# LayerNorm statistics and rows loaded in two halves, and the attention items spread unevenly, in a hybrid encoder on eight cores

## The chip, the cores and the metric

The program runs on the 8 cores of one Trainium2 chip. Every core runs the same instructions on its own 1024 prompt frames and one sample sequence, and no core waits for another. The metric is the device time of the slowest core, in microseconds (us). PE is TensorE, DVE is VectorE, ACT is ScalarE, POOL is GpSimd; SP (SyncE) issues DMAs.

## The reference, cut to what matters

Four layers, each with three head groups that read one projection `z = h @ w_in`:

```python
u = a_val * sigmoid(a_glu)
c = causal_dwconv(concat([conv_left, u]), conv_w, conv_b)          # width 31, 512 channels
c = silu(layer_norm(c, conv_ln_g, conv_ln_b))                      # over the 512 channels of a frame
y_a = (c @ w_pw + b_pw) * silu(a_gate)                             # group A
y_b = sliding_window_attention(bq, bk, bv, sinks, bias) * silu(b_gate)   # group B, 64-frame blocks
y_c = memory_attention(cq, mem_k, mem_v) * silu(c_gate)            # group C
x = x + concat([y_a, y_b, y_c]) @ w_out
```

Each layer begins with an RMSNorm of x; one more follows the last layer. The change touches `layer_norm` and the places at which group B's blocks are worked on.

## The kernel before, in words

All engines walk one list, `plan`, made by `make_plan`. The projections and the output are PE's backbone: `("p", l, m, i)` is the projection of 128 output columns m for frame tile i of layer l (16 matmuls of 300 to 512 columns), `("mkv", l, k)` a memory projection, `("o", l, m, i)` an output tile. They are laid end to end on a time axis that counts these tiles alone, in us of the planner. All other work is given a due time on that axis, the list is sorted by it, and each engine takes from it, in that order, what is its own. So a due time fixes only the order of the instructions in each queue; when they run is set by semaphores. An engine's queue is strictly in order: an instruction that waits holds all that stand behind it.

The events that matter here, in the order of a layer:

- Query and key projections (m 12 to 21), then the memory query and the `mkv` tiles, then the convolution's inputs (m 4 to 7 and 0 to 3), the gates of A and C (m 8 to 11, 34 to 37), the gates of B (m 22 to 29, four m at a time for each of three tiles), then `o`.
- Group B's attention in *items*, one for each 64-frame block: `S` (four groups of four matmuls), DVE's maximum, ACT's exponentials, `D1` and `D2` (sums, normalisation), `T` (a transpose of the probabilities by DMA, issued by SP), `AV`. P and PT, the tiles of an item, are double buffered. Items are spread at an even pitch from the end of the query projections to the second tile of the B gates: 23, 21, 19 and 17 items in the four layers, 11.2 to 11.4 planner us apart. Memory attention (`MS`, `MT`, `MA`) is spread beside the convolution and the A and C gates.
- The convolution: after the last tile of each channel chunk c, SP stores u to DRAM (`CW`) and loads it in another layout (`CR`); PE's `CV` follows at 7.5 planner us from that tile. DVE writes the result to `cst`, SP stores it to the DRAM tensor `cd`, and PE sums values and squares (`Sp`).
- LayerNorm: the sums become mean times rstd, and rstd, for every frame, in `lst` (8 partitions); `Lb` stores them to the DRAM tensor `ld`. Then for each quarter k of the frames: `LR` (SP) loads x from `cd` (four DMAs, one for each 128 channels) and the two statistics rows from `ld`, each broadcast to 128 partitions; `L1` (DVE) multiplies and subtracts; `LT` (ACT's tanh and affine, then DVE) makes swish; `PW` (PE, then DVE) is the pointwise projection. There is one set of buffers, so `LR` of a quarter waits until `LT` of the quarter before it is done (`cbb_set`).
- The frames of the last quarter are not contiguous: the 16 sample frames lie four columns behind the others. In the kernel before, `LR` of k = 3 therefore issues two DMAs where the other quarters issue one, the second of them with rows of two elements (8 bytes), for x and for the statistics alike.

The first five loads of x for the output (`ol`) stand just before `o` in the plan. Weights go through a ring of six slots that POOL's queue fills.

Of the kernel before, what the change touches and what calls it, by code (L numbers as in the profile page):

```python
# [6 lines left out]
F32 = mybir.dt.float32  # L7
# [6 lines left out]
L = 4  # L14
# [276 lines left out]
def make_plan():  # L291
# [40 lines left out]
    for l in range(L):  # L332
# [141 lines left out]
def build_body(nc, es):  # L474
# [21 lines left out]
    ld = [nc.dram_tensor("ld%d" % l, [16 * (conv_len(l) - 8)], F32).ap() for l in range(L)]  # L496
# [94 lines left out]

    def ln_width(l, k):
        return (conv_len(l) - 10) // 4 + (2 if k == 3 else 0)

    def lnx_of(l, k):
        w = ln_width(l, k)
        return at(za, 11072, 32 * w, F32).rearrange("p (c h t) -> p c h t", c=4, h=8)

    def cbb_of(l, k):
        w = ln_width(l, k)  # L600
        return at(za, 16960, 32 * w, BF16).rearrange("p (c t) -> p c t", c=4)

    def rows_of_ln(l, k):
        w = ln_width(l, k)
        return at(za, 19904, 16 * w, F32).rearrange("p (k h t) -> p k h t", k=2, h=8)
# [16 lines left out]
    ls_ln = sem("ls_ln"); ls_rs = sem("ls_rs"); ls_mr = sem("ls_mr"); ld_st = sem("ld_st"); ln_land = sem("ln_land")  # L622
# [77 lines left out]
    with nc.Block() as block:  # L700

        @block.gpsimd
        def _(e):
# [4 lines left out]
            for ev in plan:  # L708
# [19 lines left out]
                elif kind == "small":  # L728
                    l = ev[1]
                    if l > 0:  # L730
                        e.wait_ge(toe_set, 16 * l)
                        full(e, ("AV", l - 1, "s"))
                        e.wait_ge(ln_sub, 4 * l)
# [23 lines left out]
                elif kind == "wp":  # L757
# [3 lines left out]
                    e.dma_start(out=wpw, in_=w_pw_d[l].rearrange("p (m f) -> p m f", m=4)).then_inc(wpw_land, 16)  # L761
                elif kind == "Sa":
# [17 lines left out]
        def _(e):  # L780
            e.dma_start(out=par[0][:], in_=par_d[0]).then_inc(par_land, 16)
            e.dma_start(out=fpar[:], in_=fpar_d).then_inc(fpar_land, 16)
            for ev in plan:
# [87 lines left out]
                elif kind == "Lb":  # L871
                    l = ev[1]
                    n = conv_len(l) - 4
                    e.wait_ge(ls_mr, l + 1)
                    w = ln_width(l, 0)
                    for k in range(4):
                        e.dma_start(out=ld[l][16 * w * k:16 * w * k + 16 * w].rearrange("(k h t) -> h k t", k=2, h=8), in_=lst[:, :, w * k:w * k + w]).then_inc(ld_st, 16)
                    e.dma_start(out=ld[l][64 * w:64 * w + 32].rearrange("(k h t) -> h k t", k=2, h=8), in_=lst[:, :, n - 2:n]).then_inc(ld_st, 16)
                elif kind == "LR":
                    _, l, k = ev  # L880
                    n = conv_len(l) - 4
                    if k == 0:
                        full(e, ("LS", l))
                        e.wait_ge(u_st[0], 32 * (l + 1))
                        e.wait_ge(u_st[1], 32 * (l + 1))
# [3 lines left out]
                        full(e, ("MA", l, "s"))  # L889
                        e.wait_ge(ld_st, 80 * (l + 1))  # L890
                    else:
                        e.wait_ge(cbb_set, 16 * l + 4 * k)
                    w = ln_width(l, 0)
                    src = cd[l].rearrange("(c p h) t -> p c h t", c=4, h=8)
# [767 lines left out]
```

## Time and profile before

| | |
|---|---|
| median of 3 runs | 2842.14 us (2813.95 to 2845.69) |
| the profiled execution | 2823.83 us |
| its slowest core (core 5) | span 2822.3 us |
| its fastest core (core 3) | span 2709.6 us |
| PE busy on core 5 | 2325.7 us, 82% of the span |
| DVE, ACT, POOL busy | 1290.3, 1021.7, 272.9 us |
| granted TensorE clock, core 5 | 0.928 of full speed |

How to read it: the span is from the first to the last instruction of a core; the profiled execution's own time is 1.5 us over the span of its slowest core. Busy shares are means over stages with different limits, so the views below go stage by stage. "Idle before" is the time in which an engine stood still ahead of an instruction, and the name behind `<-` is what ended it.

### The profile page before, as it was taken

Reading aid. Unit: us, or ns where it says so; the run is one execution under the profiler, and the core shown is the slowest. Engines: PE = TensorE matmul, PEld = TensorE weight load, DVE = VectorE, ACT = ScalarE, POOL = GpSimd, SP = SyncE. Lnnn points to the kernel's source line nnn. Section 1 sums busy time; section 2 is a strip of 40 time slices with the busy share of each in tenths; the row PEclk is TensorE's granted clock in tenths of the full one; section 3 lists DMA queues with packets and bytes.
Section 4 is the critical chain, followed back from the end, with each engine's and each line's share of the span. In section 5 each row is a group of like instructions: output and inputs, shape, how many; then the busy total and the mean of one; then the engine's idle time right before and its main releaser. Section 6 shows DMA issues by size and latency. Waiting matters only on the chain.

```text
span 2822.3 us, 47372 instructions; the slowest of 8 cores (2709.6 to 2822.3 us)
## 1 busy us (share of the span) xinstructions
PE 2325.7 (82%) x15104; PEld 1341.1 (48%) x15104; DVE 1290.3 (46%) x2907; ACT 1021.7 (36%) x2966; POOL 272.9 (10%) x414
## 2 busy tenths in 40 slices
PE   4898987848999988868399999978499878877596
PEld 3454543414545555534155555544255555544364
DVE  5333764523353347645234435755234424755335
ACT  6443444312332444433134244443134233433133
POOL 1000110000002001100000200100000300100003
PEclk9999998979999999989699999999799999989798
DMA  8467565443765676655187677754377587654375
GB/s 232 89 95 106 107 112 83 68 69 69 202 179 102 102 120 110 103 78 77 25 196 191 131 118 125 122 93 75 54 178 196 113 97 122 119 95 69 70 153 162
DMA packets 415376, 325.06 MB, mean 115 GB/s; under 512 B 301472, under 2 KB 364320, under 8 KB 412576
## 3 DMA queue, kind: packets, MB, share of 16 engines
q0 software_dynamic: 40672, 136.38, 31.3%
q1 hardware_dynamic: 374464, 185.65, 29.1%
q8 instruction: 129, 2.11, 0.3%
q14 instruction: 111, 0.91, 0.1%
HBM read 355.67 MB, written 61.81 MB: 148 GB/s over the span
## 4 chain that ended last, share of the span: by engine, by line
PE 54%; DMA 15%; DVE 11%; ACT 8%; issue 7%; SPq 4%; DVEq 0%; POOL 0%; ACTq 0%; POOLq 0%
PE ps L981 27%; PE ps L1148 9%; PE ps L1153 9%; DMA za<-ld 6%; DMA hx<-hx 4%; DMA ud<-za 2%; ACT hx L1247 2%; SPq L897 2%; DVE hx L1550 2%; DVE negm L1529 2%; ACT th L1305 1%; DMA za<-ud 1%; PE ps L1107 1%; PE ps L1132 1%; PE ps L1041 1%
## 5 line engine op out<-in xcount | busy, mean ns | idle before, releaser
L981 PE MATMUL ps<-hx,ring 128*128 128x512 bf16 (+9 forms) x7328 | 1391.4, 348 | 97.2 <-DVE gt L1447 69.0
L981 PEld LDWEIGHTS ps<-hx,ring 128*128 128x128 bf16 x7328 | 718.5, 100 | 678.0 <-issue 158.0
L1247 ACT ACTIVATE hx<-ps,negm 128x192 bf16<-128x192 f32 x608 | 250.1, 417 | 471.1 <-DVE negm L1529 470.9
L1148 PE MATMUL ps<-gy,ring 128*128 128x448 bf16 (+4 forms) x1536 | 306.5, 334 | 0.0
L1153 PE MATMUL ps<-gy,ring 128*128 128x512 bf16 (+6 forms) x1536 | 300.3, 337 | 1.8 <-DVE gt L1447 1.8
L1529 DVE TENSOR_REDUCE negm<-ps 128x2 f32<-128x386 f32 (+1 forms) x308 | 168.9, 551 | 200.0 <-PE ps L1048 199.8
L1641 DVE TENSOR_TENSOR za<-ps,za 128x512 f32<-128x512 f32 (+6 forms) x192 | 112.3, 585 | 306.3 <-PE ps L1153 302.4
L1148 PEld LDWEIGHTS ps<-gy,ring 128*128 128x128 bf16 x1536 | 148.0, 97 | 116.3
L1153 PEld LDWEIGHTS ps<-gy,ring 128*128 128x128 bf16 x1536 | 143.6, 98 | 117.1 <-issue 5.6
L1320 ACT ACTIVATE hx<-za,par 128x448 bf16<-128x448 f32 (+4 forms) x144 | 94.2, 654 | 275.8 <-DVE za L1641 275.8
L1225 ACT ACTIVATE th<-ps 128x512 f32<-128x512 f32 (+6 forms) x192 | 97.7, 510 | 246.3 <-PE ps L981 244.8
L719 POOL DMA_DIRECT2D ring<-w_in_r x151 | 81.2, 539 | 1092.3 <-PE ps L981 877.7
L1132 PE MATMUL ps<-za,zb 128*128 128x352 bf16 (+7 forms) x256 | 54.0, 359 | 157.0 <-DVE za L1622 145.6
L1447 DVE SCALAR_TENSOR_TENSOR gt<-th,ps 128x320 bf16<-128x320 f32 (+6 forms) x144 | 83.5, 580 | 197.8 <-ACT th L1225 197.7
L1041 PE MATMUL ps<-biasP_s,identb 128*128 128x386 bf16 x304 | 101.6, 334 | 57.1 <-ACT hx L1247 54.4
L1550 DVE TENSOR_SCALAR hx<-hx,rec 128x192 bf16<-128x192 bf16 (+1 forms) x616 | 117.9, 265 | 9.5 <-DVE rec L1544 0.7
L1247 ACT ACTIVATION_READ_ACCUMULATOR hx<-ps,negm 128x1 f32 x608 | 120.2, 198 | 0.0
L1209 ACT ACTIVATE gy<-ps 128x448 bf16<-128x448 f32 (+4 forms) x96 | 48.7, 508 | 175.6 <-PE ps L981 175.5
L1132 PEld LDWEIGHTS ps<-za,zb 128*128 128x128 bf16 x256 | 26.8, 112 | 178.9 <-issue 166.1
L1650 DVE TENSOR_TENSOR za<-za 128x320 f32<-128x320 f32 (+6 forms) x180 | 108.2, 601 | 5.0 <-ACT za L1331 4.6
L1276 ACT ACTIVATE zb<-ps,mneg 128x256 bf16<-128x256 f32 (+1 forms) x168 | 78.0, 471 | 83.1 <-DVE mneg L1557 83.0
L1613 DVE TENSOR_TENSOR za<-za 128x1408 f32<-128x1408 f32 (+7 forms) x16 | 23.0, 1437 | 181.1 <-DMA za<-ld 181.1
(180 smaller groups left out, 2513.9 us busy)
## 6 DMA issues: line engine op xcount, KB each, us to landing
ring<-w_in_r POOLq DMA_DIRECT2D x152, 512.0 KB, 7.0
ring<-w_out_r POOLq DMA_DIRECT2D x64, 512.0 KB, 6.5
ring<-w_mkv_r POOLq DMA_DIRECT2D x32, 512.0 KB, 7.4
xscr<-za SPq DMA_DIRECT2D x48, 256.0 KB, 3.0
xscr<-za SPq DMA_DIRECT2D x48, 232.0 KB, 6.6
za<-xb SPq DMA_DIRECT2D x8, 1024.0 KB, 12.9
za<-xscr SPq DMA_DIRECT2D x32, 256.0 KB, 6.3
za<-xscr SPq DMA_DIRECT2D x32, 232.0 KB, 5.0
```

The source lines that it names most:

```text
L981: mm = e.matmul(ps[:, 0:n], lhsT=wt[:, 128 * k:128 * k + 128], rhs=hT[:, k, t0:t0 + n], start=k == 0, stop=k == KC - 1)
L1041: e.matmul(ps[:, 0:386], lhsT=identb[:], rhs=biasP[:, j, :], start=True, stop=False)
L1132: mm = e.matmul(ps[:, 0:n2], lhsT=wpw[:, m, 128 * c:128 * c + 128], rhs=cbb_of(l, k)[:, c, :], start=c == 0, stop=c == 3)
L1148: e.matmul(ps[:, 0:nm], lhsT=w, rhs=y, start=False, stop=False)
L1153: mm = e.matmul(ps[:, 0:n], lhsT=w, rhs=y, start=k == 0, stop=k == KC - 1)
L1225: e.activation(out=t[:, 0:n], in_=ps[:, 0:n], func=AF.Tanh, scale=0.5).then_inc(th_set, 1)
L1247: x = e.activation(out=P[b][:, o:o + 192], in_=ps[:, 1 + 192 * kv:193 + 192 * kv], func=AF.Exp, bias=negm[b][:, q:q + 1], scale=1.0, accum ...
L1320: e.activation(out=hT[:, m, t0:t0 + n], in_=x[:, 0:n], func=AF.Copy, scale=par[(l + 1) % 2][:, m:m + 1])
L1529: e.tensor_reduce(out=m, in_=sc, axis=AX, op=ALU.max, negate=True).then_inc(s_max, 1)
L1550: x = e.tensor_scalar(out=p, in0=p, scalar1=rec[a % 2][:, q:q + 1], scalar2=None, op0=ALU.mult)
L1641: e.tensor_tensor(out=x[:, 0:n], in0=ps[:, 0:n], in1=x[:, 0:n], op=ALU.add).then_inc(ps_done(ev), 1)
L1650: e.tensor_tensor(out=acc[:, a0:a0 + n], in0=acc[:, a0:a0 + n], in1=sqt[r % 2][:, 0:n], op=ALU.add).then_inc(acc_add, 1)
```

## The change

There are three edits.

1. **Halves for quarters.** x of a half (two quarters) is loaded by four DMAs (event `LR`, now with a half and a chunk), each with a semaphore of its own, into a buffer of 12032 bytes a partition at the start of `za`. The four columns ahead of the sample frames are loaded too and computed on, and left out again by `PW`, which for k = 3 evacuates two pieces. So nothing has rows of two elements any longer. `L1` is done for each half and chunk (8 pairs of DVE instructions in a layer, on half the width, where there were 4 pairs). The loads of the second half wait, chunk by chunk, for `LT` of k = 1, and stand in the plan 30 planner us ahead of their `L1`. `cbb` (the input of `PW`) is double buffered. The loads of the first half stand 0.5 planner us after the sums (`LS`) and no longer behind the store of the statistics.
2. **Statistics.** They are stored by two DMAs, so that each half lies in DRAM in one piece, and loaded by one broadcast for each half (128 rows of 5632 and 6016 bytes in layer 0; new event `Lr`). Store and load are issued by POOL, in the queue that also loads the weights.
3. **Items.** `item_time` spreads them at half the rate from the start of the convolution's inputs (`tc`) to 20 planner us past their end (`tv`), and closer elsewhere: 9.05, 9.10, 9.16 and 8.93 planner us in the four layers, and twice that beside the convolution.

The first five loads of `ol` now wait for the last `LT` of the layer, since the x buffer lies where they land.

```diff
-        pitch = (te - ts) / len(seg)
+        tc, tv = start[("p", l, 4, 0)], end[("p", l, 3, 2)] + 20.0
+        work = [tc - ts, 0.5 * (tv - tc), te - tv]
+        def item_time(x):
+            w = x * sum(work) / len(seg)
+            if w < work[0]:
+                return ts + w
+            if w < work[0] + work[1]:
+                return tc + 2.0 * (w - work[0])
+            return tv + w - work[0] - work[1]
...
-            ta = ts + a * pitch
+            ta = item_time(a)
+            pitch = item_time(a + 1) - ta
...
-        at(tl + 6.0, "Lb", l)
-        tn = tl + 7.0
-        te = start[("o", l, 0, 0)] - 8.0
-        pitch = min((te - (tn + 22)) / 3, 24.0)
+        at(tl + 4.0, "Lb", l)
+        for c in range(4):
+            at(tl + 0.5 + 0.01 * c, "LR", l, 0, c)
+        at(tl + 4.1, "Lr", l, 0)
+        tn = tl + 13.0
+        f = min((start[("o", l, 0, 0)] - 8.0 - tn) / 86.0, 1.0)
+        t_of = [tn + 4.0, tn + 4.0 + 16.0 * f, tn + 56.0 * f, tn + 72.0 * f]
+        for c in range(4):
+            at(tn + 1.5 * c, "L1", l, 0, c)
+            at(t_of[1] + 5.0 + 0.01 * c, "LR", l, 1, c)
+            at(tn + 51.0 * f + 1.5 * c, "L1", l, 1, c)
+        at(t_of[1] + 5.1, "Lr", l, 1)
         for k in range(4):
-            t = tn + k * pitch
-            at(t, "LR", l, k)
-            at(t + 8.0, "L1", l, k)
             for c in range(4):
-                at(t + 11.5 + 1.2 * c, "LT", l, k, c)
-                at(max(t + 18.0, end[("p", l, 11, 2)] + 1.0) + 1.2 * c, "PW", l, k, c)
+                at(t_of[k] + 1.2 * c, "LT", l, k, c)
+                at(max(t_of[k] + 6.5, end[("p", l, 11, 2)] + 1.0) + 1.2 * c, "PW", l, k, c)
...
+                elif kind == "Lr":
+                    _, l, hf = ev
+                    w = 2 * quarter(l)
+                    if hf == 0:
+                        full(e, ("LS", l))
+                        e.wait_ge(u_st[0], 32 * (l + 1))
+                        e.wait_ge(u_st[1], 32 * (l + 1))
+                        e.wait_ge(ld_st, 32 * (l + 1))
+                        src = ld[l][0:16 * w]
+                    else:
+                        e.wait_ge(ln_sub, 8 * l + 4)
+                        src = ld[l][16 * w:16 * (conv_len(l) - 4)]
+                    e.dma_start(out=rows_of_ln(l, hf), in_=src.unsqueeze(0).to_broadcast([128, 16 * half_width(l, hf)])).then_inc(lr_land, 16)
...
-                    for c in range(4):
-                        e.dma_start(out=lnx_of(l, k)[:, c, :, 0:w], in_=src[:, c, :, w * k:w * k + w]).then_inc(ln_land, 16)
-                        if k == 3:
-                            e.dma_start(out=lnx_of(l, k)[:, c, :, w:w + 2], in_=src[:, c, :, n - 2:n]).then_inc(ln_land, 16)
-                    for r in range(2):
-                        e.dma_start(out=rows_of_ln(l, k)[:, r, :, 0:w], in_=stat[r].unsqueeze(0).to_broadcast([128, 8, w])).then_inc(ln_land, 16)
-                        if k == 3:
-                            tail = ld[l][64 * w + 16 * r:64 * w + 16 * r + 16].rearrange("(h t) -> h t", h=8)
-                            e.dma_start(out=rows_of_ln(l, k)[:, r, :, w:w + 2], in_=tail.unsqueeze(0).to_broadcast([128, 8, 2])).then_inc(ln_land, 16)
+                    elif hf == 1:
+                        e.wait_ge(cbb_set, 16 * l + 5 + c)
+                    w = 2 * quarter(l)
+                    src = cd[l].rearrange("(c p h) t -> p c h t", c=4, h=8)[:, c, :, w * hf:w * hf + half_width(l, hf)]
+                    e.dma_start(out=lnx_of(l, hf)[:, c], in_=src).then_inc(lx_land[c], 16)
```

SP's queue in layer 0, before, from the last transposes ahead of LayerNorm to the first loads for the output (`hx<-hx` is an item's transpose, `zb<-zb` one of memory attention; 182 frames a row, 44 in a quarter):

```order
L828 DMA_TRANSPOSE zb<-zb 128x8x128
L877 DMA ld<-lst 8x2x44 x4
L878 DMA ld<-lst 8x2x2
L897 DMA za<-cd 128x8x44 x4
L901 DMA za<-ld 128x352 x2
L819 DMA_TRANSPOSE hx<-hx 128x12x128 x2
...
L897 DMA za<-cd 128x8x44
L899 DMA za<-cd 128x8x2
...
L901 DMA za<-ld 128x8x44
L904 DMA za<-ld 128x8x2
...
L919 DMA za<-xT 128x448
```

The same stretch of SP's queue now:

```order
L913 DMA cd<-cst 128x2x182
L926 DMA za<-cd 128x8x88 x4
L872 DMA_TRANSPOSE zb<-zb 128x8x128
L863 DMA_TRANSPOSE hx<-hx 128x12x128 x4
L926 DMA za<-cd 128x8x94 x4
L863 DMA_TRANSPOSE hx<-hx 128x12x128 x4
L939 DMA za<-xT 128x448
```

SP has eight loads of x in place of 16 and four of 8-byte rows, and none of the statistics. Those now stand in POOL's queue of layer 0, between weight loads:

```order
L743 DMA ring<-w_in_r 128x2048
L791 DMA ld<-lst 8x2x88
L792 DMA ld<-lst 8x2x94
L805 DMA za<-ld 128x1408
L743 DMA ring<-w_in_r 128x2048
L785 DMA zb<-w_pw_r 128x2048
L743 DMA ring<-w_in_r 128x2048 x3
L805 DMA za<-ld 128x1504
L743 DMA ring<-w_in_r 128x2048 x4
```

Ahead of the second line POOL waits for `lst`, ahead of the fourth for the landing of the store. DVE's queue in layer 0, before, where the last quarter begins among the gates of B (L1447 and L1462 are one gate tile, L1613 and L1615 are `L1`):

```order
L1447 SCALAR_TENSOR_TENSOR gt<-th,ps 128x464
L1462 TENSOR_TENSOR gy<-gt,gy 128x7x64
L1465 TENSOR_TENSOR gy<-gt,gy 128x16
L1613 TENSOR_TENSOR za<-za 128x1472
L1615 TENSOR_TENSOR za<-za 128x1472
```

And now, where the second half begins (L1467 and L1482 are a gate tile, L1549 an item's maximum, L1634 and L1636 are `L1`):

```order
L1467 SCALAR_TENSOR_TENSOR gt<-th,ps 128x448
L1482 TENSOR_TENSOR gy<-gt,gy 128x7x64
L1549 TENSOR_REDUCE negm<-ps 128x2
L1634 TENSOR_TENSOR za<-za 128x752
L1636 TENSOR_TENSOR za<-za 128x752
L1467 SCALAR_TENSOR_TENSOR gt<-th,ps 128x448
```

The one wide pair has become narrow pairs with gate tiles between them, one tile of the B gates earlier.

## Rows read from the trace of the kernel before

**Rows 1.** All cores: span and mean granted TensorE clock; fastest and slowest.

```profile
core 3: 2709.6 us, clock 0.944
...
core 5: 2822.3 us, clock 0.928
```

**Rows 2.** Waits on core 5, whole span: total us, times, longest.

```profile
DVE za L1613 <- DMA za<-ld: 181.1, 8, 43.7
...
PE ps L1132 <- DVE za L1622: 145.6, 16, 41.7
...
PE ps L981 <- DVE gt L1447: 69.0, 5, 41.2
...
PE ps L1067 <- DMA hx<-hx: 62.3, 11, 13.4
...
PE ps L1041 <- ACT hx L1247: 54.4, 25, 17.6
```

**Rows 3.** The chain that ended last: start, us; first and last of four.

```profile
584.82 47.08 DMA za<-ld
...
2627.21 28.87 DMA za<-ld
```

**Rows 4.** DVE's timeline, layer 0, last quarter: start, us, instruction, idle before.

```profile
631.99 1.69 DVE L1613 TENSOR_TENSOR za<-za 128x1472 f32<-128x1472 f32 x1 [36.96 <-DMA za<-ld]
```

**Rows 5.** PE's timeline beside it.

```profile
644.04 1.39 PE L1132 MATMUL ps<-za,zb 128*128 128x368 bf16 x4 [41.68 <-DVE za L1622]
```

**Rows 6.** The last statistics load (L904): who waited for it, total us, times.

```profile
  DVE za L1613: 144.3, 4
```

**Rows 7.** Windows from the second B tile's start to the last gate, four layers.

```profile
586.60:685.80 99.20, 56.23 (x274) 27.23 (x273) 25.92 (x49) 14.16 (x24) 3.69 (x7) 0.79 0.26 47
...
sum 371.90, PE 212.54 PEld 114.39 DVE 112.06 ACT 63.99 POOL 14.77; mean PE 53.13 PEld 28.60 DVE 28.02 ACT 16.00 POOL 3.69
```

**Rows 8.** DMA issues: line, count, KB each, median us to landing.

```profile
za<-cd SPq DMA_DIRECT2D x16, 176.0 KB, 4.7
...
za<-ld SPq DMA_DIRECT2D x8, 176.0 KB, 6.7
...
za<-cd SPq DMA_DIRECT2D x16, 8.0 KB, 4.2
...
kzs<-ckT POOLq DMA_DIRECT2D x8, 16.0 KB, 8.1
...
za<-ld SPq DMA_DIRECT2D x8, 8.0 KB, 27.5
```

**Rows 9.** Core 3: what ended DVE's idle time before L1613.

```profile
  DMA za<-ld: 97.8, 8
```

**Rows 10.** Windows of the first B tile, where quarter k = 2 runs, four layers.

```profile
sum 146.60, PE 113.18 PEld 62.40 DVE 76.51 ACT 52.90 POOL 1.24; mean PE 28.30 PEld 15.60 DVE 19.13 ACT 13.22 POOL 0.31
```

**Rows 11.** DVE's timeline, layer 0, the first quarter's first instruction.

```profile
471.22 1.62 DVE L1613 TENSOR_TENSOR za<-za 128x1408 f32<-128x1408 f32 x1 [10.51 <-DMA za<-ld]
```

**Rows 12.** SP's timeline in that stretch: start, us of issue.

```profile
448.95 1.94 SPq L877 DMA_DIRECT2D ld<-lst  x4
...
459.30 4.41 SPq L901 DMA_DIRECT2D za<-ld  x2
463.86 26.17 SPq L819 DMA_TRANSPOSE hx<-hx  x2
```

**Rows 13.** PE's timeline: one `AV`, then one of four `S` groups.

```profile
472.88 0.58 PE L1067 MATMUL ps<-hx 128*128 128x512 bf16 x1 [7.41 <-DMA hx<-hx]
...
474.11 5.24 PE L981 MATMUL ps<-hx,ring 128*128 128x464 bf16 x16
479.18 0.33 PE L1041 MATMUL ps<-biasP_s,identb 128*128 128x386 bf16 x1
...
479.46 0.22 PE L1048 MATMUL ps<-hx,gy 128*128 128x128 bf16 x1
```

**Rows 14.** Waits of PE on core 5, whole span.

```profile
PE ps L1107 <- DMA za<-ud: 22.7, 9, 5.1
```

More of the change, by code:

```diff
@@ L495, in build_body @@
     cd = [nc.dram_tensor("cd%d" % l, [4096, conv_len(l) - 4], F32).ap() for l in range(L)]
-    ld = [nc.dram_tensor("ld%d" % l, [16 * (conv_len(l) - 8)], F32).ap() for l in range(L)]
+    ld = [nc.dram_tensor("ld%d" % l, [16 * (conv_len(l) - 4)], F32).ap() for l in range(L)]
     def sb(name, shape, dt):
@@ L761, in _ @@
                     e.dma_start(out=wpw, in_=w_pw_d[l].rearrange("p (m f) -> p m f", m=4)).then_inc(wpw_land, 16)
+                elif kind == "Lb":
+                    l = ev[1]
+                    n = conv_len(l) - 4
+                    e.wait_ge(ls_mr, l + 1)
+                    w = 2 * quarter(l)
+                    e.dma_start(out=ld[l][0:16 * w].rearrange("(k h t) -> h k t", k=2, h=8), in_=lst[:, :, 0:w]).then_inc(ld_st, 16)
+                    e.dma_start(out=ld[l][16 * w:16 * n].rearrange("(k h t) -> h k t", k=2, h=8), in_=lst[:, :, w:n]).then_inc(ld_st, 16)
+                elif kind == "Lr":
[11 more added lines that the diff above has]
+                    e.dma_start(out=rows_of_ln(l, hf), in_=src.unsqueeze(0).to_broadcast([128, 16 * half_width(l, hf)])).then_inc(lr_land, 16)
                 elif kind == "Sa":
@@ L870, in _ @@
                                 in_=cst[r % 2][:, 0:2 * n].rearrange("p (g t) -> p g t", g=2)).then_inc(cst_st[r % 2], 16)
[L871 to L878, printed above, removed]
                 elif kind == "LR":
-                    _, l, k = ev
-                    n = conv_len(l) - 4
-                    if k == 0:
+                    _, l, hf, c = ev
+                    if hf == 0 and c == 0:
                         full(e, ("LS", l))
-                        e.wait_ge(u_st[0], 32 * (l + 1))
-                        e.wait_ge(u_st[1], 32 * (l + 1))
                         last = r_no[("CV", l, 15)] + 1
@@ L911, in _ @@
                     if n_in == 0:
-                        full(e, ("CV", l, 15))
-                    if n_in == 5:
                         e.wait_ge(cbb_set, 16 * (l + 1))
@@ L1592, in _ @@
                     if l > 0:
-                        e.wait_ge(ld_st, 80 * l)
+                        e.wait_ge(ld_st, 32 * l)
                     ps = full(e, ev)
@@ L1618, in _ @@
                     w = ln_width(l, k)
-                    if c == 0 and k > 0:
-                        full(e, ("PW", l, k - 1, 3))
+                    if c == 0 and k >= 2:
+                        full(e, ("PW", l, k - 2, 3))
                     e.wait_ge(ln_v, lt_no[ev] + 1)
                     e.scalar_tensor_tensor(out=cbb_of(l, k)[:, c, :].rearrange("p (t h) -> p t h", h=8), in0=th[th_no[ev] % 2][:, 0:8 * w].rearrange("p (h t) -> p t h", h=8),
-                                           scalar=1.0, in1=lnx_of(l, k)[:, c].rearrange("p h t -> p t h"), op0=ALU.add, op1=ALU.mult).then_inc(cbb_set, 1)
+                                           scalar=1.0, in1=lnq_of(l, k)[:, c].rearrange("p h t -> p t h"), op0=ALU.add, op1=ALU.mult).then_inc(cbb_set, 1)
                 elif kind == "PW":
                     _, l, k, m = ev
-                    n = 8 * ln_width(l, k)
+                    n = 8 * quarter(l)
                     bh = der[l % 2][:, 16 + m:17 + m]
```

65 lines of the change are left out of this document (35 added, 30 removed).

## The prediction

> **What bounds the kernel now.** I read the cores first, then who waits for whom, then the chain, then windows by stage. PE is busy for 2325.7 of the slowest core's 2822.3 us, so the question is what ends the other 497. The waits put DVE's L1613, the first instruction of `L1`, behind the statistics' load for 181.1 us, and PE behind DVE's `LT` (L1622) and behind DVE's gate evacuation (L1447) for 145.6 and 69.0 us [rows 2]. The reader is to see that these are one thing. The chain has four long pieces on that load, one in each layer, of 47 down to 29 us [rows 3]. In layer 0 DVE stands still for 36.96 us ahead of L1613 [rows 4], and PE, with its PSUM banks full and `PW` waiting, for 41.68 us [rows 5]. DVE waits for the very last DMA of k = 3 in all four layers, 144.3 us together [rows 6]. The windows around these four stalls are 371.9 us long and hold 212.5 us of PE work, which leaves **159.4 us of PE idle** [rows 7].
>
> Why is that load slow? The four kinds of LayerNorm load separate it [rows 8]. Rows of 8 bytes from `cd` land in 4.2 us, rows of 176 bytes in 4.7, the statistics for k < 3 and their main part for k = 3 together in 6.7; only the 8-byte rows of the *broadcast* take 27.5 us at the median, and 47.1 at worst, as the chain shows. So it isn't the small row alone but 1024 small reads of the same few bytes, by all cores at once. The cores confirm that this is where they differ: core 3, at 2709.6 us [rows 1], waited 97.8 us for these loads [rows 9] where core 5 waited 181.1 [rows 2]; that difference, 83 us, is most of the 113 us between them.
>
> At this point the Trainium skill has a rule that would place the fault elsewhere: "DMA: Bandwidth & Descriptors", Specifications, says that transfers need pieces of at least 512 bytes for line rate, and that below it the engine reads, modifies and writes. By that the new x rows of 352 bytes would stay slow; the two `cd` lines of [rows 8] show no such cost at 8 or 176 bytes, so I follow the trace.
>
> **The last quarter.** The change has no 8-byte rows, one broadcast of 128 long rows for a half, and issues the second half's loads about 30 planner us ahead of its `L1` (20 in layer 3, where the plan is squeezed), with PE work of the items on top. Even the 27.5 us of the worst kind would be nearly covered. What stays is what a quarter costs when its loads are there: the chain ACT, DVE, PE through `LT`. The first B tile, where k = 2 ran without waiting, shows it: 146.6 us long, 113.2 busy, 33.4 idle in four layers, 8.4 in each [rows 10]. So 159.4 becomes 33.4: **-126**.
>
> **The first quarter.** DVE's other waits for the load are 181.1 - 144.3 = 36.8 us, 10.5 of them in layer 0 [rows 2, 6, 11]. There SP issued the store of the statistics at 448.95, then four loads of x, the broadcasts only at 459.30, and `L1` began at 471.22 [rows 11, 12]: a chain of 22 us. Now x is loaded ahead of the statistics, and after the store only one broadcast follows. Its price isn't in the trace. It has 128 rows of 5632 bytes, 704 KB against 176 KB for a quarter's row. From below it is the 6.7 us of a quarter's row. From above, if all that this takes over the 4.2 us of the smallest load goes by bytes read from one place, it is 4.2 + 4 x 2.5 = 14 us [rows 8]. I take 10, midway. The store through POOL: 4 us as the smallest load, at worst the 8.1 of a small POOL load [rows 8]. So the chain is 4 + 10 = 14 us, between 11 and 22, where it was 22. But `L1` now also stands one tile, some 4 us, earlier in DVE's queue. DVE's wait in layer 0 goes from 10.5 to 10.5 - 8 + 4 = 6.5, and the four together by the same share from 36.8 to about 22, with bounds of 8 and 60: **-15**, between -29 and +23. Queued behind the waiting `L1` are the gate evacuations, and PE waits for those after two tiles, so I let PE have all of it. On POOL the weights stand behind the waits for `lst` and for the store, but each is loaded five tiles ahead, about 16 us, twice the slower POOL load of [rows 8]; I put that at nothing, and the projection weights of `PW`, one place further back, too.
>
> The same page of the Trainium skill ("Issuing engine by pattern") gives simple loads to SP and says that its path is generally the faster. By its fit for POOL's path, 2.0 us plus the bytes over 436 KB a us, the broadcast would take 3.7 us, an estimate from that page; with it the first quarters' wait would nearly vanish, and the sum would be some 20 us lower.
>
> **Transposes behind LayerNorm's loads.** On SP a transpose stood behind the six loads: at 463.86 it was issued right after them, and PE waited 7.41 us for it [rows 12, 13]. That is one of eleven waits for `T`, 62.3 us in all [rows 2], and there are four such places in the program, one in each layer. Fewer and earlier loads free SP: **-10**, a little more than this one wait, between 0 and 4 x 7.4 = 30.
>
> **The items.** Nothing is removed, only moved: of 80, about 20 instead of 32 lie beside the convolution, 60 instead of 48 elsewhere. An item is PE's time too: `AV` is 1.23 us, one `S` group 0.50, so 3.2 together [rows 13]. Two effects oppose each other. Where items are dense, more PE work lies between an item's `T` and its `AV` and covers more of the transpose; PE's waits for ACT's exponentials, 54.4 us [rows 2], lie partly beside the convolution, where `MS` shares the two banks, and fall there. Beside the convolution cover is lost: between the last input tile and `CV`, which waits for u to go to DRAM and back (22.7 us in nine waits [rows 14]), half an item's pace is gone: 7.5 planner us held 7.5/11.2 = 0.67 items and now hold 0.33 fewer, 1.1 us; 16 such places make at most 17 us. From below, halved ACT waits there give back about 10. I take **+5**, between -20 and +45.
>
> **L1 itself.** Its 32 instructions become 64 of half the width; a wide one takes 1.62 us for 1408 elements [rows 11], so the work is equal and the second set of fixed costs, about 0.1 us each, lies under PE: 0. After a stall PE runs some us at its lower clock: the first window's granted share is 0.79 [rows 7]. Nearly all of it is idle time anyway, 0. The `ol` loads wait for the last `LT`, which stands well ahead of them in every layer, as it did for the sixth of them before: 0.
>
> **The sum.** 2822.3 - 126 - 15 - 10 + 5 = 2676, and 1.5 around the span: **2678 us**. Core 3, which had least of the stall, starts 113 us lower, so I take core 5 for the slowest still. The profiled execution, 2823.8, is 18 us below the median of 2842.1. Part of that spread is the stall itself, which goes; I add 2 us and forecast **2680**, 5.7% below the median. That is far outside 2%, about what a measurement can tell from no change.
>
> **Rivals.**
> - *The broadcast is slow in its new form.* For: it still reads one place 128 times, on 8 cores, and twice the bytes of a quarter in one go; and the first half has no head start. Against: k < 3, with rows of 1408 bytes, was quick. If it lands in 22 us instead of 10, each first half waits 12 us more, 48 in all: 2728.
> - *The conv chain loses its cover and the dense items wait.* For: PE already waits at nine of the 16 places, and transposes took up to 13.4 us of waiting. Against: fewer transposes beside it make u's trip shorter. With the upper bound of +45 for +5: 2720.
> - *The stall does not go.* If the second half's loads came late because they wait for `LT` of k = 1 and the queue, and 25 us of it stayed in each layer: 2680 + 70 = 2750.
> - *Slower than before.* P has two buffers. With items 9 planner us apart, ACT may not write the exponentials of item a+2 before item a's transpose has landed; the transpose's landing would then hold ACT, and behind it the evacuation of the projections. Each of the 60 dense items would have to cost 142/60 = 2.4 us before the gain is gone; at 4 us each, 240 in all, it is 2920. Against: the waits for transposes are now 62.3 us for 80 items, 0.8 each, and 4 is five times that.
> - *The items gain more than I grant*, with waits for ACT and `T` down by half: 58 us less than before where I have a net 5 of loss and 10 of gain: about 2630.
>
> **How the numbers follow.** Forecast, 2650 to 2705: 0.66. Slow broadcast 0.10, lost cover 0.10, the stall half there 0.03, items gain more 0.08, slower 0.02, the rest near no change 0.01. The range from 2630 to 2740 takes in the bounds and the first two rivals, and leaves out about 0.15. Faster by over 2% means below 2785: all but the last two, **0.96**; within 2% 0.02; slower 0.02.
>
> **What would show it.** In the changed profile L1634, the new first instruction of `L1`, waits for nothing in the second half, and 3 to 8 us for `za<-ld` in the first. The chain has no piece of over 15 us on `za<-ld`. PE's idle time from the second B tile to the last gate is 30 to 50 us in place of 159. PE's waits on `za<-ud` are 20 to 40 us, its waits on `hx<-hx` 40 to 60. Core 3 and core 5 come closer. I am wrong if a broadcast lands later than 15 us after its issue, if PE's wait for `T` or for ACT's exponentials passes 100 us, or if `CV` waits over 50 us for u.

## The result and the profile after

The changed kernel takes **2646.75 us** (median of 4 runs, 2643.56 to 2664.71), the kernel before 2843.91 in the runs beside it. The ratio is **0.937, with an interval of 0.927 to 0.948**: faster, where 2680 us was forecast. All ratios here leave out executions in which the cores of one or both dies ran slower at a lower granted clock (one of the four of the kernel before, 3028.22 us), so this one isn't the quotient of the two medians. The profiled execution took 2664.71 us, of which the slowest core's span is 2662.6; it is now core 3.

Busy time of each engine in the profiled execution (the page's first part), its share of the span, and the instructions:

```profile
PE 2318.5 (87%) x15104; PEld 1340.8 (50%) x15104; DVE 1300.6 (49%) x2955; ACT 1022.5 (38%) x2966; POOL 280.4 (11%) x430
```

The work is what it was, and less of the span is idle. The cores, span and mean granted clock, for the two that [rows 1] speak of:

```profile
core 3: 2662.6 us, clock 0.947
...
core 5: 2626.1 us, clock 0.952
```

Core 3 lost 47 us and core 5 196. The 113 us between them are now 36, the other way round. L1634, the new first instruction of `L1`, on core 5 (duration min/median/max in ns, first and last start, forms, then what DVE stood idle for ahead of it), answers to [rows 2, 6]:

```profile
L1634 DVE TENSOR_TENSOR za<-za x32: 682/808/943, 438.2 to 2440.0; 128x704 f32<-128x704 f32 x4, 128x752 f32<-128x752 f32 x4, 128x640 f32<-128x640 f32 x4, 128x688 f32<-128x688 f32 x4
its engine sat idle before it (us, times) until:
  DMA za<-ld: 0.8, 1
```

That is 0.8 us in place of 181.1. The landing of LayerNorm's loads (KB each, median us from issue to landing), for the widest layer, answers to [rows 8]:

```profile
za<-ld POOLq DMA_DIRECT2D x1, 752.0 KB, 7.8
za<-ld POOLq DMA_DIRECT2D x1, 704.0 KB, 5.0
...
ld<-lst POOLq DMA_DIRECT2D x1, 5.5 KB, 2.4
```

A broadcast of 704 KB lands in 5.0 us, where the small one took 27.5. On the chain of waits of core 3 the one piece on this load is short:

```profile
2390.53 5.04 DMA za<-ld
```

Windows of core 5 over the four first B tiles and the four stretches from the second B tile to the last gate, busy us and sum, answer to [rows 10] and [rows 7]:

```profile
sum 126.00, PE 109.11 PEld 61.67 DVE 69.41 ACT 44.35 POOL 1.58; mean PE 27.28 PEld 15.42 DVE 17.35 ACT 11.09 POOL 0.40
...
sum 237.50, PE 212.08 PEld 115.65 DVE 114.56 ACT 66.92 POOL 14.76; mean PE 53.02 PEld 28.91 DVE 28.64 ACT 16.73 POOL 3.69
```

The second says 25.4 us of idle PE in the four last stretches, where 159.4 were, with the same 212 us of work in them. What PE waits for now, on core 3 and then on core 5 (total us, times, longest):

```profile
PE ps L1152 <- DVE za L1643: 65.3, 15, 10.2
PE ps L1087 <- DMA hx<-hx: 57.6, 11, 15.4
PE ps L1061 <- ACT hx L1267: 50.8, 22, 7.2
PE ps L1127 <- DMA za<-ud: 20.3, 8, 4.1
```

```profile
PE ps L1152 <- DVE za L1643: 63.6, 15, 10.2
PE ps L1087 <- DMA hx<-hx: 20.6, 7, 15.7
```

The two cores' waits for items' transposes (`hx<-hx`) differ by 37 us, about as much as their spans (36 us). `PW` behind `LT`, 145.6 us before, is 64 on core 5.

One wait is new. ACT's exponentials (L1267) now stand for the transpose of an earlier item, which has to leave P first; on core 3:

```profile
ACT hx L1267 <- DMA hx<-hx: 31.3, 6, 15.0
```

It is 17 to 31 us on the eight cores here, and the kernel before has it on none.

### The profile page after: what moved, and what is told of

Read it like the earlier page. It is cut to its first block, busy times and chain, and to the rows that moved or that the text cites. A ratio compares the mean times of both kernels' runs of the same rounds, so it can differ in the third digit from the quotient of the medians.

```text
span 2662.6 us, 47392 instructions; the slowest of 8 cores (2623.3 to 2662.6 us)
## 1 busy us (share of the span) xinstructions
PE 2318.5 (87%) x15104; PEld 1340.8 (50%) x15104; DVE 1300.6 (49%) x2955; ACT 1022.5 (38%) x2966; POOL 280.4 (11%) x430
## 4 chain that ended last, share of the span: by engine, by line
PE 61%; DMA 11%; DVE 11%; ACT 8%; issue 7%; SPq 1%; POOL 1%; DVEq 0%; ACTq 0%; POOLq 0%
PE ps L1001 32%; PE ps L1168 10%; PE ps L1173 9%; DMA hx<-hx 5%; DMA ud<-za 2%; ACT hx L1267 2%; DVE hx L1570 2%; DVE negm L1549 2%; PE ps L1152 2%; DMA za<-ud 1%; PE ps L1127 1%; ACT th L1325 1%; PE ps L1061 1%; ACT za L1327 1%; DVE hx L1683 1%
## 5 line engine op out<-in xcount | busy, mean ns | idle before, releaser
L1267 ACT ACTIVATE hx<-ps,negm 128x192 bf16<-128x192 f32 x608 | 249.6, 417 | 401.1 <-DVE negm L1549 369.7
L1549 DVE TENSOR_REDUCE negm<-ps 128x2 f32<-128x386 f32 (+1 forms) x308 | 168.4, 552 | 191.4 <-PE ps L1068 190.8
L1467 DVE SCALAR_TENSOR_TENSOR gt<-th,ps 128x320 bf16<-128x320 f32 (+6 forms) x144 | 83.5, 580 | 198.6 <-ACT th L1245 198.5
L1267 ACT ACTIVATION_READ_ACCUMULATOR hx<-ps,negm 128x1 f32 x608 | 120.9, 199 | 0.0
L1351 ACT ACTIVATE za<-za 128x320 f32<-128x320 f32 (+6 forms) x180 | 95.2, 529 | 0.0
L1531 DVE TENSOR_TENSOR za<-maskJ_s,wc 128x1280 bf16<-128x1280 bf16 x64 | 94.9, 1483 | 0.0
```

Source lines behind the costliest of these rows:

```text
L1267: x = e.activation(out=P[b][:, o:o + 192], in_=ps[:, 1 + 192 * kv:193 + 192 * kv], func=AF.Exp, bias=negm[b][:, q:q + 1], scale=1.0, accum ...
L1351: e.activation(out=sqt[r % 2][:, 0:n], in_=x[:, 0:n], func=AF.Square).then_inc(xo_sq, 1)
L1549: e.tensor_reduce(out=m, in_=sc, axis=AX, op=ALU.max, negate=True).then_inc(s_max, 1)
```

## The experiments

Every kernel here computes the whole reference. PE's idle time below is the sum over four layers, averaged over the six cores on which no matmul record is missing, and counts from the first projection tile to the last output tile; the 42 to 44 us ahead of and behind these are left out, alike in all kernels. Ratios are to the kernel before, run beside each.

### The small rows taken out, and put back one by one

The first kernel, `no_tail`, is the old one in its old order, on SP, in quarters, but with no 8-byte rows: the last quarter takes the row's end in one piece, with four columns that no gate uses, as the changed kernel's second half does.

```diff
     def ln_width(l, k):
-        return (conv_len(l) - 10) // 4 + (2 if k == 3 else 0)
+        return (conv_len(l) - 10) // 4 + (6 if k == 3 else 0)
...
-                    for k in range(4):
+                    for k in range(3):
...
-                    e.dma_start(out=ld[l][64 * w:64 * w + 32].rearrange("(k h t) -> h k t", k=2, h=8), in_=lst[:, :, n - 2:n]).then_inc(ld_st, 16)
+                    e.dma_start(out=ld[l][48 * w:16 * n].rearrange("(k h t) -> h k t", k=2, h=8), in_=lst[:, :, 3 * w:n]).then_inc(ld_st, 16)
```

> The kernel before, with its quarters, its item pitch and its order, and one edit: the last quarter is loaded with the four columns ahead of the sample frames, so x and both statistics rows are one DMA each, as for the other quarters, with no rows of 8 bytes. Theory A (the stall is the broadcast of 8-byte rows, and nothing else of the change is needed against it): L1's wait in the last quarter goes from about 144 us to under 25, and the ratio is 0.95 to 0.96. Theory B (the loads of a quarter are late because they wait for the quarter before, so a head start is needed): the wait keeps more than 60 us and the ratio is above 0.97.

Measured: ratio 0.950 (0.944 to 0.956). `L1` of the slowest core waits 30.0 us for loads, 5.9 of them in the last quarters:

```profile
L1614 DVE TENSOR_TENSOR za<-za x16: 1215/1482/1817, 489.1 to 2519.5; 128x1408 f32<-128x1408 f32 x3, 128x1280 f32<-128x1280 f32 x3, 128x1152 f32<-128x1152 f32 x3, 128x1024 f32<-128x1024 f32 x3
its engine sat idle before it (us, times) until:
  DMA za<-ld: 30.0, 6
```

So the stall goes with the small rows alone: no half, no head start and no other queue is needed. The next two put small rows back into this kernel, `x_tail` those of x, `stat_tail` those of the statistics:

```diff
-                    xcuts = [0, wk]
+                    xcuts = [0, wk - 2, wk] if k == 3 else [0, wk]
```

```diff
-                    scuts = [0, wk]
+                    scuts = [0, wk - 2, wk] if k == 3 else [0, wk]
```

> The kernel without 8-byte rows, but with x of the last quarter in two DMAs a chunk again, the second with rows of 8 bytes (1024 rows each, 4 DMAs a layer); the statistics in one piece. Theory A (only rows that all partitions read from one place are slow): the same time as without them, within 10 us. Rival (any row of 8 bytes is slow, because it is far under the size for line rate): 60 us or more of the stall return.

Measured: 0.951 (0.942 to 0.961), waits for `za<-ld` of 40.0 us, 15.1 of them in the last quarters. By time the small rows of x cost nothing that can be measured. DVE does wait longer with them, 5 to 16 us in the last quarters of the eight cores where `no_tail` has 0 to 6; that is a tenth of the stall.

> The same, but the other way round: x in one piece, and each statistics row of the last quarter as a broadcast of 192-byte rows and one of 8-byte rows. Theory A: the stall is back in full, L1 waits 110 to 170 us in the last quarters. Rival: it stays away, under 40 us.

Measured: 0.964 (0.935 to 0.992, from two runs), waits of 56.3 us, 34.0 of them in the last quarters. This fell short of the full stall of 144 that I expected. Two kernels tried the obvious reasons: `stat_halves` splits the last quarter's statistics in the middle (`scuts = [0, wk // 2, wk]`: as many extra DMAs, 100-byte rows), and `both_tails` has both tails at once, so as many loads as the kernel before.

> The same again with the statistics of the last quarter as two broadcasts of rows of 100 bytes (92, 84 and 76 in the later layers), so as many rows read from one place as with the 8-byte tail, but none tiny. Theory A1 (the number of rows that read one place counts, some 10 ns each): the stall is as long as with the tail, 110 to 170 us. Theory A2 (their being 8 bytes long counts, in a broadcast): under 60 us.

Measured: 0.958 (0.954 to 0.962), waits of 39.1 us, 18.2 in the last quarters.

> The kernel with the last quarter in one piece, and now both tails of 8-byte rows again, for x and for the statistics, but with the statistics' tail read from eight places 200 bytes apart (in the kernel before they lie in 64 bytes in a row). Each tail alone gave the last quarters 10 to 17 us (x) and some 35 us (statistics) of waiting on the slowest core, against 144 before. Theory C (the stall needs both, since 12 DMAs of 1024 rows each are queued one behind the other): 110 us or more. Theory D (it is where the 8-byte rows lie: 1024 reads of one 64-byte place): the two simply add, 40 to 60 us.

Measured: 0.967 (0.960 to 0.975), waits of 74.2 us, 54.6 in the last quarters. That is about the two tails' waits added up. Still no full stall, with the same number of loads, nearly the same row sizes (192 and 8 bytes in layer 0, where the kernel before has 176 and 8) and the same 1024 small reads in a broadcast, each few bytes read by 128 partitions. So the prediction's cause ("1024 small reads of the same few bytes") isn't enough, and neither was my account of `stat_tail` before it ran.

### Where the small rows are read from

One thing was left different. In the kernel before, the eight 8-byte pieces that a core broadcasts lie side by side in DRAM, in 64 bytes; in `stat_tail` they are the ends of eight rows, 200 bytes apart in the widest layer. `packed_tail` is `stat_tail` with the pieces side by side again, in a copy that one more small store writes; `spread_tail` is `packed_tail` with the pieces of that copy 64 bytes apart, in the store as in the load (only the load is shown).

```diff
+                    e.dma_start(out=ld[l][16 * n:16 * n + 32].rearrange("(k h t) -> h k t", k=2, h=8), in_=lst[:, :, n - 2:n]).then_inc(ld_st, 16)
...
+                        if k == 3:
+                            tail = ld[l][16 * n + 16 * r:16 * n + 16 * r + 16].rearrange("(h t) -> h t", h=8)
+                            e.dma_start(out=rows_of_ln(l, k)[:, r, :, wk - 2:wk], in_=tail.unsqueeze(0).to_broadcast([128, 8, 2])).then_inc(ln_land, 16)
```

```diff
-                            tail = ld[l][16 * n + 16 * r:16 * n + 16 * r + 16].rearrange("(h t) -> h t", h=8)
+                            tail = ld[l][16 * n + 16 + 128 * r:16 * n + 144 + 128 * r].rearrange("(h t) -> h t", h=8)[:, 0:2]
```

> The kernel with the last quarter in one piece, x included, with the statistics' tail as 8-byte rows again and now read from a copy in which the eight 8-byte pieces of a row lie in 64 bytes in a row, as in the kernel before. Only the place of the source differs from the run with a tail read from eight places. Theory D (1024 reads of one 64-byte place are slow): 100 us or more of waiting in the last quarters, and the landing of the tail at over 20 us. Theory C (both tails are needed): some 35 us, and 11 us to land.

Measured: **0.999 (0.994 to 1.004)**, waits of 186.7 us, 143.5 in the last quarters, against 144.3 before [rows 6]:

```profile
L1618 DVE TENSOR_TENSOR za<-za x16: 1218/1481/1825, 470.1 to 2655.7; 128x1408 f32<-128x1408 f32 x3, 128x1280 f32<-128x1280 f32 x3, 128x1152 f32<-128x1152 f32 x3, 128x1024 f32<-128x1024 f32 x3
its engine sat idle before it (us, times) until:
  DMA za<-ld: 186.7, 8
```

Its chain of waits has the long pieces of [rows 3] back:

```profile
1330.33 41.40 DMA za<-ld
1987.81 41.71 DMA za<-ld
2626.28 29.37 DMA za<-ld
```

> The kernel in which the tail's 8-byte pieces lay in 64 bytes in a row (ratio 0.9988, 30 us to land), with the same pieces now 64 bytes apart, so 512 bytes for a row of the statistics. If it is one 64-byte place that saturates, the stall goes: 11 us to land and a ratio of 0.955 to 0.968. If a larger place does (a page of memory of 512 bytes or more), it stays above 20 us to land and 0.98.

Measured: 0.966 (0.956 to 0.976, from two runs), waits of 48.4 us, 28.4 in the last quarters. For each of the two statistics rows SP issues the long part (192 KB in layer 0) and then the 8-byte tail. The landing of both, in `packed_tail`:

```profile
za<-ld SPq DMA_DIRECT2D x2, 192.0 KB, 16.3
...
za<-ld SPq DMA_DIRECT2D x8, 8.0 KB, 29.9
```

The same two in `spread_tail`:

```profile
za<-ld SPq DMA_DIRECT2D x2, 192.0 KB, 8.7
...
za<-ld SPq DMA_DIRECT2D x8, 8.0 KB, 12.5
```

And the 8-byte rows in `stat_tail`:

```profile
za<-ld SPq DMA_DIRECT2D x8, 8.0 KB, 10.8
```

The number of pieces, their size and their queue are the same in all three. Read from one place of 64 bytes they land in 29.9 us, read from eight places in 12.5 or 10.8; 29.9 is near what the kernel before had (27.5). It is so on every core: the medians of the eight cores are 21.4 to 29.9 us in `packed_tail`, 9.8 to 13.7 in `spread_tail` and 9.4 to 13.7 in `stat_tail`. Both kernels with a copy moved the same number of DMA packets, so the packed pieces weren't merged or split:

```profile
DMA packets 398736, 325.45 MB, mean 115 GB/s; under 512 B 284832, under 2 KB 347680, under 8 KB 395936
```

```profile
DMA packets 398736, 325.45 MB, mean 120 GB/s; under 512 B 284832, under 2 KB 347680, under 8 KB 395936
```

What is issued behind the first small load is held up too, and what is issued ahead of it isn't. Over all cores and layers the long part ahead of it lands in 6.8 us at the median (8.1 in `spread_tail`), the one behind it in 23.1 (9.6), and the second small load in 33.9 (12.7). SP itself stands in the issue of that last one, for 16.80 us in layer 0 of `packed_tail` and 4.44 in `spread_tail`:

```profile
580.31 16.80 SPq L909 DMA_DIRECT2D za<-ld  x1
```

```profile
584.84 4.44 SPq L909 DMA_DIRECT2D za<-ld  x1
```

Most of the gain hangs on the place: 0.999 against 0.966 and 0.964. PE's idle time from the second B tile to the last gate (one of the stages in the table below) splits it more finely. It is 140.2 us before and 135.8 in `packed_tail`, 45.0 in `spread_tail`, 49.0 in `stat_tail`, 37.7 in `stat_halves`, 31.7 in `x_tail` and 23.6 in `no_tail`: some 90 us for the place, and some 20 for having the extra small loads at all. Why one place of 64 bytes is slow isn't shown.

### The rest of the change

`items_only` is the kernel before with the new pace of the items and nothing else. `even_items` is the changed kernel with the old pace:

```diff
-            ta = item_time(a)
-            pitch = item_time(a + 1) - ta
+            ta = ts + a * pitch
```

> The kernel before with the new spreading of the attention items alone; LayerNorm as it was. My prediction's term: plus 5 us, between minus 20 and plus 45, ratio 1.00 (0.993 to 1.016). The rival that the items gain: minus 20 to minus 40 us, ratio 0.986 to 0.993, seen as less idle of PE beside the convolution and in the memory projections.

> The changed kernel with the items at the old even pitch. If the items' term is plus 5 us as I predicted, it is as fast as the changed kernel (2647 us, ratio 0.937) or a little faster; if the uneven items gave the 33 us that the forecast missed, it is at 2665 to 2690 us, ratio 0.944 to 0.953.

> The changed kernel itself, beside the three others on this chip: a ratio of 0.937, within 0.01.

Measured: `items_only` 0.997 (0.993 to 1.001); `even_items` 0.942 (0.936 to 0.948). The changed kernel once more, as `control`, came to 0.944 (0.936 to 0.953); it ran on another chip than `even_items`, so the two are compared through their ratios. By time the pace of the items makes no difference. The windows by stage show that it is two differences of opposite sign. PE idle, us:

| stage, four layers | before | items_only | no_tail | even_items | after | control |
|---|---|---|---|---|---|---|
| memory's query and projections | 39.4 | 26.0 | 38.5 | 50.9 | 32.0 | 25.3 |
| inputs of the convolution | 49.4 | 42.1 | 44.9 | 48.2 | 41.4 | 39.9 |
| the convolution's tail | 24.3 | 21.4 | 23.0 | 24.8 | 19.0 | 19.0 |
| gates of A and C, first half of LayerNorm | 86.5 | 91.3 | 78.3 | 72.0 | 94.9 | 95.7 |
| first B tile | 33.7 | 38.5 | 33.1 | 16.7 | 16.8 | 16.8 |
| second B tile to last gate | 140.2 | 144.8 | 23.6 | 25.4 | 25.4 | 25.4 |
| all else | 46.6 | 49.4 | 45.1 | 47.3 | 49.2 | 50.6 |
| sum | 420.1 | 413.5 | 286.5 | 285.3 | 278.7 | 272.7 |

"First B tile", here and in [rows 10], is the stretch from the first tile of m 22 to its third, which takes in two frame tiles; "second B tile to last gate" starts at that third tile. The gates of A and C count from the first tile of m 11. A row for one kernel is a mean over cores that can lie far apart: in the memory stages they go from 26 to 54 us before and from 35 to 77 in `even_items`, with the same items in the same places.

Such a row is read from windows like these of core 5, over the gates of A and C: the kernel before, the changed one, `even_items`, in that order.

```profile
sum 329.40, PE 236.58 PEld 130.91 DVE 160.86 ACT 127.88 POOL 12.88; mean PE 59.14 PEld 32.73 DVE 40.21 ACT 31.97 POOL 3.22
```

```profile
sum 353.90, PE 261.06 PEld 142.56 DVE 192.70 ACT 153.03 POOL 22.38; mean PE 65.27 PEld 35.64 DVE 48.17 ACT 38.26 POOL 5.60
```

```profile
sum 311.40, PE 236.29 PEld 132.06 DVE 177.75 ACT 137.40 POOL 22.03; mean PE 59.07 PEld 33.02 DVE 44.44 ACT 34.35 POOL 5.51
```

PE stands 92.8, 92.8 and 75.1 us (sum less PE). The dense items bring 25 us more PE work into the stretch, and with it 17.7 us more idle time. In the memory stages they take idle time away; core 5 of the changed kernel and of `even_items`:

```profile
sum 266.20, PE 239.78 PEld 161.48 DVE 90.20 ACT 113.29 POOL 25.42; mean PE 59.94 PEld 40.37 DVE 22.55 ACT 28.32 POOL 6.35
```

```profile
sum 279.30, PE 238.31 PEld 156.10 DVE 74.84 ACT 101.99 POOL 26.24; mean PE 59.58 PEld 39.03 DVE 18.71 ACT 25.50 POOL 6.56
```

That is 26.4 against 41.0. The waits say what the pace of the items does, in both pairs of kernels that differ in it alone (means of the six cores, the even pace first):

- In the gates of A and C PE waits more for ACT's exponentials: 15.5 us in `even_items` and 43.2 after the change, 30.9 before and 57.7 in `items_only`. Over the whole span they are 34.5 and 49.4, 50.6 and 68.4. On core 5 over the whole span, after the change and in `even_items`:

```profile
PE ps L1061 <- ACT hx L1267: 50.0, 22, 7.3
```

```profile
PE ps L1051 <- ACT hx L1257: 36.6, 26, 3.2
```

- In the memory stages PE waits less for transposes: 44.4 and 22.7 us, 32.3 and 16.1. There ACT pays for it: nearly all of its new wait for the transposes that must leave P lies in these stages. The kernel before, `no_tail` and `even_items`, all with the even pace, have that wait on no core; `items_only` has 5 to 30 us of it and `control` 6 to 33.

Two more kernels take one part back each. `late_second` issues the second half's loads right ahead of its `L1`, and `stats_on_sp` moves the store and the broadcasts of the statistics from POOL's branch into SP's, with not a line of them changed.

```diff
-            at(t_of[1] + 5.0 + 0.01 * c, "LR", l, 1, c)
+            at(tn + 50.0 * f + 0.01 * c, "LR", l, 1, c)
...
-        at(t_of[1] + 5.1, "Lr", l, 1)
+        at(tn + 50.1 * f, "Lr", l, 1)
```

> The changed kernel, with the second half's loads of x and of the statistics put right ahead of their L1 in the plan instead of 30 us of the planner earlier. I costed the head start as what hides the loads. If each second half now waits for its loads, some 8 us after the issue, L1 waits 20 to 35 us in all and the time rises by 15 to 30 us (ratio 0.943 to 0.948). Rival: PE has enough queued work to ride over 8 us, the waits are there and the time rises by less than 8 us.

Measured: 0.940 (0.930 to 0.950). `L1` waits 2.6 us in all on the slowest core, for x, and not the 20 to 35 that I expected; PE stands 278.6. From the second B tile to the last gate PE stands 27.7 us where `control` has 25.4, so the head start of some 30 planner us is worth about 2 us of idle time there and nothing that the time shows.

> The changed kernel, with the store and the broadcast of the statistics issued by SP, as in the kernel before, instead of by POOL; x is still loaded ahead. The Trainium skill gives plain transfers to SP as the faster path. If the path matters: L1's first wait, now about nothing, can't shrink, but the statistics land 1 to 2 us sooner; same time within 5 us. Rival: SP now stands still while it waits for lst and for the store, with the transposes of items and memory attention behind it, and PE waits 10 to 30 us more for hx<-hx and zb<-zb.

Measured: 0.943 (0.937 to 0.949), PE idle 279.6. The two broadcasts of layer 0 land in 6.7 and 5.4 us from SP:

```profile
za<-ld SPq DMA_DIRECT2D x1, 752.0 KB, 6.7
za<-ld SPq DMA_DIRECT2D x1, 704.0 KB, 5.4
```

and in 8.9 and 5.7 from POOL in `control`:

```profile
za<-ld POOLq DMA_DIRECT2D x1, 752.0 KB, 8.9
za<-ld POOLq DMA_DIRECT2D x1, 704.0 KB, 5.7
```

Over all eight broadcasts and all cores it is 5.8 us from SP and 6.6 from POOL. The Trainium skill ("DMA: Bandwidth & Descriptors", Issuing engine by pattern) gives simple loads to SP as generally the faster path; the landings agree, by 0.8 us. The time shows neither a gain nor a loss: in the gates of A and C PE stands 104.4 us where `control` has 95.7, and there it waits 11.5 us for items' transposes, which share SP, where it waited 2.5.

## Why the prediction was right, and where it was wrong

**The last quarter, -126.** Right in place and size. On core 5 the stretch went from 159.4 to 25.4 us of idle PE, -134. I took for its rest what a quarter costs in the first B tile; it came out at 6.4 a layer where I had 8.4. Lead time, which I named as part of the reason, is not: `no_tail` reaches 23.6 with the old distance of 8 planner us between loads and `L1`, and `late_second` loses 2 us.

**Why the load was slow.** I read from [rows 8] that the small row alone isn't to blame but many reads of the same few bytes. The first half stands: `x_tail` is at 0.951. The second was incomplete. It isn't enough that many partitions read the same few bytes: 1024 small reads of a core land in 12.5 us from eight places 64 bytes apart and in 29.9 from one place of 64 bytes, and long rows land quickly from one place too (704 KB in 5.0 us). The rule of the Trainium skill that I weighed there ("DMA: Bandwidth & Descriptors", Specifications: pieces of under 512 bytes fall short of line rate) would have placed the fault in all short rows; `x_tail` and `spread_tail`, with 15.1 and 28.4 us of waiting in the last quarters where 144 were, go against that as the cause of this stall.

**The first B tile, 0.** Mis-sized: it gave -16.5 (33.4 to 16.9 on core 5) that had no term in the sum. I had used this tile as the yardstick of a quarter that waits for nothing, and didn't ask what halves do to the tile itself. The three kernels in halves in the table have 16.7 or 16.8, the three in quarters 33 to 39. The changes that make halves do it; it is PE's wait for `LT` there that shrinks, from 25.0 us in `no_tail` to 12.9 after the change. Whether the narrower `L1`, its earlier place or the second `cbb` buffer brings that was not tried.

**The first quarter, -15.** The new broadcast was mis-sized at 10 us: it takes 5.0, and the store, taken as 4, 2.4. Of the wait of 22 us that I left to `L1`, and of the 3 to 8 us that I said its first half would show, 0.8 us is there in all four layers, below my lower bound of 8. So DVE's wait fell by 36 us, not 15. PE got less than that, not all of it as I had assumed: with items at their old pace this stage fell from 86.5 to 72.0, -15 as forecast, by two errors that cancel; that the number came out is luck. In the changed kernel it didn't fall at all, 92.8 and 92.8 on core 5, because of the items, as `even_items` with 75.1 shows.

**The items, +5.** The sum is near nothing, as I had it, but the parts are other ones. I put the cost beside the convolution; there PE's idle time fell, by 8 us at its inputs and 5 in its tail (table, before to after), though the waits for u rose by 6 to 10 us (15.7 to 26.0 in `items_only`, 16.9 in `even_items` to 22.6). I had waits for the exponentials fall by about 10 beside the convolution. Outside the gates of A and C they do fall, by 9 to 13 us in the means of six cores, but in those gates, of which I had said nothing, they rise by 27 and 28, which is more than the cost of +23 there against `even_items`. What makes ACT late in that stretch was not tried. The gain is where I had it in kind, more cover for the transposes, and lies in the memory stages: -19 and -26 against `even_items`, -13 for `items_only`, with the scatter between cores said above. Together the pace is worth -7 to -13 us of idle PE (285.3 to 278.7 and 272.7), which no interval here separates from zero. PE's waits for u were as forecast (20.3 and 24.5 us in a range of 20 to 40), and on core 3 the waits for transposes too (57.6 in 40 to 60), on core 5 well below (20.6).

**Transposes behind the loads, -10.** Open in size. Core 5's waits for them fell from 62.3 to 20.6 us, but core 3's rose from 35.2 to 57.6. In the means of the six cores they are 57.3 before, 53.1 in `no_tail`, 52.5 in `even_items` and 34.4 after: by these freeing SP gives some 5 us, far less than the cores differ by, and the rest of the fall comes with the pace of the items.

**The slowest core.** I took core 5 to stay the slowest; it is core 3, with 2662.6 us against 2676 in my sum. Core 5 alone came to 2626.1: the sum was 50 us too high for it. Of these 8 are the last quarter, 16 the first B tile, and about 34 the memory stages and the convolution (49.5 to 26.4, 46.8 to 37.6, 25.2 to 18.9 on core 5: 39 in all, where +5 stood for all items and -10 for the transposes); 8 more are PE's busy time, 2325.7 to 2317.3 at a granted clock of 0.952 in place of 0.928, which I had put at nothing; the first quarter's missing -15 goes the other way. That the profiled execution lies 13 us under the sum and not 50 is luck: another core set it.

Of the rivals none came with its price. The broadcast isn't slow in its new form (4.8 to 8.1 us in the four layers, against 22). The mechanism of the last but one, *slower than before*, did come: with two buffers for P, ACT now waits for transposes before it may write exponentials, 17 to 31 us on each core where there was nothing. It comes to well under the 142 us that would have undone the gain, and in the memory stages, where it lies, PE's idle time fell all the same. The result lies 3 us below the 2650 to 2705 that I gave the forecast's own case, toward the items that gain more. Of that rival's two waits the one for transposes fell (57.3 to 34.4 in the mean) and the one for exponentials did not (50.6 to 49.4). The chances also had 0.97 for all but the last two rivals, where I wrote 0.96.

Left open: a kernel with dense items only ahead of the convolution and the even pace behind it would, by the table, join the better half of each (72 in the gates of A and C, 25 to 32 in the memory stages). It wasn't run. By the table it could be worth at most the 23 us of that stretch, 0.9%. Also open is what the halves and the rest of the change add to the simple cure: the intervals of `no_tail` (0.944 to 0.956) and of the changed kernel (0.927 to 0.948, 0.936 to 0.953) overlap, and in idle PE it is 8 to 14 us.

## What to carry to other kernels

When a tiny load sits at the end of a long wait, look at where its pieces are read from, not only at how large they are: here a broadcast of 8-byte pieces out of one packed spot of 64 bytes held up what was behind it, and the cure was a few junk columns more and one long row, or for most of it a spread layout, without any reordering. Find this out by removing the small piece alone before crediting a new schedule with the gain: here that one edit alone gives a ratio of 0.950, and the whole change 0.937 or 0.944. And when work is moved from one stage to others, cost the stage that receives it as well as the one that is relieved.

## What the runs showed of the hardware

- 1024 reads of 8 bytes on each core land in 29.9 us from one place of 64 bytes (27.5 in the kernel before), in 12.5 from eight places 64 bytes apart and in 10.8 from eight places up to 200 bytes apart, all with eight cores reading. The long load issued between two of them, 192 KB in layer 0, is held up as well (over all cores and layers 23.1 us with the tails in one place, 9.6 with them 64 bytes apart); the one ahead of both isn't (6.8 and 8.1).
- A broadcast of one row of 5632 bytes to 128 partitions, 704 KB in all, landed in 5.0 to 5.7 us. In bytes it is 88 times the small one.
- The eight long broadcasts of a program landed in 5.8 us in the mean from SP's queue and in 6.6 from POOL's.
